# The last two experts of a hybrid decoder step: own tile first, register loads earlier, and a tile's final rows ahead of the last product

## The chip, the cores and the metric

One core of one Trainium2 chip runs the whole program. The metric is the device time in microseconds (us) of one execution. Engines are named as in the profile: PE (TensorE), PEld (its weight loads), DVE (VectorE), ACT (ScalarE), POOL (GpSimd), SP (SyncE, which here only issues DMAs). A "q" behind a name is that engine's instruction queue.

## The reference

One decoder layer over 512 prompt tokens and 8 sample tokens of width 1024. What matters here is its last part, a mixture of experts with top 2 of 32, and the final norm:

```
combine[t, e]  = weight of expert e for token t (two experts are not zero)
for e in range(32):
    a = t @ w_gate[e];  u = t @ w_up[e]                 # 1024 -> 512 each
    out += combine[:, e] * ((silu(a) * u) @ w_down[e])  # 512 -> 1024
x = x + out
y = x * rsqrt(mean(x * x) + eps) * final_norm_g
```

All values are 32-bit floats. The weights of an expert are 6 MB: gate and up in two pieces of 2 MB, down in one.

## The kernel before, in words

**Experts.** The tokens of an expert are taken in tiles of 64 rows. Each expert has one own tile, and some have a second one, which the program finds at run time: a table `xb` holds for each expert the range `x0` to `x1` of such further tiles, and each engine reads it into registers (`value_load`) and branches on it. `further` is the code of a second tile on each engine. In this input expert 30 has one second tile and expert 31 has none.

**One tile.** GpSimd gathers the 64 rows (`xg`, for second tiles `xxg`). PE transposes them (`x_T`), DVE scales them into `xgT` or `xxgT`, PE multiplies by gate and up (`gate_up`: gate into partitions 0 to 63 of a PSUM bank, up into 64 to 127), ACT takes the silu, DVE the product (`hh`, `xhh`), PE transposes it (`h_T`), ACT copies it, PE multiplies by the down weights (`down`), ACT and DVE copy the halves of the result out, and GpSimd scatters it to `y2_d` in memory. Even experts use `psA`, odd ones `psB`; a second tile uses the other one.

**Weights.** SP loads 2 MB units into a ring of ten slots in the order of `UNITS`. The semaphore `w_full[s]` says that slot `s` is full. The last units are (29, down), (30, gate/up 0), (30, gate/up 1), (30, down) and the three of expert 31.

**The end.** Expert 30's and 31's own tiles are not scattered: PE adds them by a matmul with `picks`, a matrix that holds each row's token and weight (`kept`). All other results come back from memory: once the second tile's scatter has landed (`rest_out`), SP reads `y2_d` (L412, two reads for each of five tiles of token rows, in `LAST_ORDER`), beside `x2_d`, which it asked for earlier (L405, after expert 29's down). Both count into `y_in[t]`. DVE adds them with the combine weights into `x2` (`add_rows`, two instructions for each tile), the four full tiles having 128 rows and one having 8. ACT squares and takes the root, DVE scales (`scaled`), SP stores.

**Order by hand.** Every engine works through its instructions as they are written. On PE, `tile_step(s)` does expert s's `gate_up`, expert s-1's `h_T`, the transposes of expert s+1 (`turn_rows`) and expert s-1's `down`. After `tile_step(29)` the rest is written out: `h_T` of expert 29, `turn_rows(31)`, three register loads, `turn_further` (the transposes of expert 30's second tile), `down` of expert 29, `further` for expert 30, then its own `gate_up`, then `gate_up` of expert 31 with `h_T` of expert 30 in its middle (`turn_h`), `down` of 30, `h_T` and `down` of 31, and the sums `rest` and `kept`. `rest(0)` waits for the first `add_rows`.

Of the kernel before, what the change touches and what calls it, by code (L numbers as in the profile page):

```python
# [22 lines left out]
NG, EPG, NE = 4, 8, 32  # L23
DE = 512
C = 64
NX = 2 * NTOK // C
# [14 lines left out]
def build(nc, a, o):  # L41
    f32, i32, bf16 = mybir.dt.float32, mybir.dt.int32, mybir.dt.bfloat16
    ALU, ACT, AX = mybir.AluOpType, mybir.ActivationFunctionType, mybir.AxisListType
    ctx = ExitStack()
    with ctx:
# [31 lines left out]
        def view(at, *shape):  # L77
            return at_word(ARENA + at, *shape)
# [62 lines left out]
        xgT = view(21504, 2, KD, C)  # L141
# [3 lines left out]
        sg, hh = gated, gated  # L145
# [17 lines left out]
        def as_bf16(v):  # L163
# [44 lines left out]
        xb = sb("xb", [1, NE + 1], i32)  # L208
# [7 lines left out]
        psA = ctx.enter_context(nc.psum_tensor("psA", [128, 4, 512], f32))  # L216
        psB = ctx.enter_context(nc.psum_tensor("psB", [128, 4, 512], f32))
# [38 lines left out]
        xgT_ps, xgT_ev, gu_ps, sg_rdy, h_done, hT_ps, hT_ev, dn_ps, y0_ev, y1_ev = map(  # L256
            sem, "xgT_ps xgT_ev gu_ps sg_rdy h_done hT_ps hT_ev dn_ps y0_ev y1_ev".split())
# [10 lines left out]
        LAST_ORDER = (0, 1, 2, 4, 3)  # L268
# [152 lines left out]
        def _(act):  # L421
# [181 lines left out]
            def further(x0, x1, other):  # L603

                with act.If(x0 < x1), act.Fori(x0, x1) as x:
                    act.wait_ge(xx_gu, x + 1)
                    A(xsg[64:128], other[0:64, 1, :], ACT.Silu).then_inc(xx_sg, 1)
                    act.wait_ge(xx_hT, x + 1)
                    A(xhT, other[:, 2, 0:256].rearrange("p (k c) -> p k c", k=4), ACT.Copy).then_inc(xx_hTev, 1)
                    act.wait_ge(xx_dn, x + 1)  # L610
                    A(xyst[0:C, 0:512], other[0:64, 0, :], ACT.Copy).then_inc(xx_y0, 1)
# [27 lines left out]
            tile_step(NE - 3, NE // 2 - 2, 1)  # L639
            tail(NE - 3, NE // 2 - 2, 1)  # L640
            x0, x1, x2_ = (act.value_load(xb[0:1, NE - 2 + k:NE - 1 + k], min_val=0, max_val=NX) for k in range(3))
            further(x0, x1, psB)
            act.wait_ge(gu_ps, NE - 1)
            A(sg[64:128, 0, :], psA[0:64, 1, :], ACT.Silu).then_inc(sg_rdy, 1)
            further(x1, x2_, psA)
            act.wait_ge(hT_ps, NE - 1)
            A(hT[:, 0, :, :], psA[:, 2, 0:256].rearrange("p (k c) -> p k c", k=4), ACT.Copy).then_inc(hT_ev, 1)
# [28 lines left out]
        def _(dve):  # L676
            V = nc.vector
# [380 lines left out]
            def tail(s, n_stored, u):  # L1058

                dve.wait_ge(dn_ps, s + 1)  # L1060
                stored(dve, n_stored, u)
                V.tensor_copy(yst[0:C, u, 512:1024], (psA, psB)[u][64:128, 3, :]).then_inc(y1_ev, 1)  # L1062
# [8 lines left out]
            def further(x0, x1, ps, other, turned=False):  # L1071

                with dve.If(x0 < x1), dve.Fori(x0, x1) as x:
                    if not turned:
                        further_xT(x, ps)
                    dve.wait_ge(xx_sg, x + 1)
                    V.tensor_tensor(xhh[0:64], xsg[64:128], other[64:128, 1, :], ALU.mult).then_inc(xx_h, 1)  # L1077
                    dve.wait_ge(xx_dn, x + 1)
                    V.tensor_copy(xyst[0:C, 512:1024], other[64:128, 0, :]).then_inc(xx_y1, 1)
                    if turned:  # L1080
                        with dve.If(x + 1 < x1):
                            further_xT(x + 1, ps)
# [53 lines left out]
            with dve.If(x0 < x1):  # L1136
                further_xT(x0, psA)
            tail(NE - 3, NE // 2 - 2, 1)
            further(x0, x1, psA, psB, turned=True)
            dve.wait_ge(y_out[0], 16 * (NE // 2 - 1))  # L1140
            picks_of(0).then_inc(picks_rdy, 1)
            dve.wait_ge(sg_rdy, NE - 1)
            V.tensor_tensor(hh[0:64, 0, :], sg[64:128, 0, :], psA[64:128, 1, :], ALU.mult).then_inc(h_done, 1)
            further(x1, x2_, psB, psA)
            dve.wait_ge(sg_rdy, NE)
            V.tensor_tensor(hh[0:64, 1, :], sg[64:128, 1, :], psB[64:128, 1, :], ALU.mult).then_inc(h_done, 1)

            def add_rows(t):
                r = ROWS[t]
# [5 lines left out]
                        link(ins)  # L1155
                ins.then_inc(f_acc, 1)

            for t in LAST_ORDER:
                add_rows(t)

            def add_kept(n, t):
# [183 lines left out]
        def _(pe):  # L1345
# [246 lines left out]
            def gate_up(out, xT, e, halfway=None):  # L1592
                for k in range(KD):
                    if k == 4 and halfway:
                        halfway()
                    unit, count = place_of(e, k // 4)
                    if k % 4 == 0:
                        pe.wait_ge(w_full[unit], count)
                    w = as8(unit)
                    mm(out[0:64], xT[:, k, :], w[:, k % 4, :], k == 0, k == KD - 1)  # L1600
                    ins = mm(out[64:128], xT[:, k, :], w[:, 4 + k % 4, :], k == 0, k == KD - 1)
                return ins
# [6 lines left out]
            def down(out, hT_, e):  # L1609
                unit, count = place_of(e, 2)  # L1610
                pe.wait_ge(w_full[unit], count)
                for k in range(4):
                    for h in range(2):
                        ins = mm(out[64 * h:64 * h + 64], hT_[:, k, :], as4(unit)[:, k, 512 * h:512 * h + 512], k == 0, k == 3)
                return ins
# [12 lines left out]
            def further(x0, x1, ps, other, e, n_xT, half_used=None, release=True, n_h=0, turned=False):  # L1628

                with pe.If(x0 < x1), pe.Fori(x0, x1) as x:  # L1630
                    if not turned:
                        turn_further(x, ps)
                    pe.wait_ge(xx_Tev, x + 1)
                    if n_h:
                        pe.wait_ge(h_done, n_h)
                    gate_up(other[:, 1, :], xxgT, e, (lambda: half_used(x + 1 >= x1)) if half_used else None).then_inc(xx_gu, 1)
                    if release:
                        with pe.If(x + 1 >= x1):
                            pe.drain().then_inc(gu_used, 1)
                    wait_before(xx_h, x + 1)  # L1640
                    h_T(other[:, 2, :], xhh[0:64]).then_inc(xx_hT, 1)
                    pe.wait_ge(xx_hTev, x + 1)
                    pe.wait_ge(xgT_ev, n_xT)
                    down(other[:, 0, :], xhT, e).then_inc(xx_dn, 1)
                    pe.wait_ge(xx_y0, x + 1)
                    pe.wait_ge(xx_y1, x + 1)
                    if turned:
                        with pe.If(x + 1 < x1):
                            turn_further(x + 1, ps)
# [6 lines left out]
            def tile_step(s, before=True, split=False):  # L1656

                u = s % 2
                ps, other = (psA, psB)[u], (psA, psB)[1 - u]
                pe.wait_ge(xgT_ev, s + 1)  # L1660
                if split:
                    x0, x1 = bounds[s:s + 2]

                def half_used(none_left):
                    with pe.If(none_left):
                        pe.drain().then_inc(gu_half, 1)

                gate_up(ps[:, 1, :], xgT[:, u], s, (lambda: half_used(x0 >= x1)) if split else None).then_inc(gu_ps, 1)
                if before:
                    wait_before(h_done, s)  # L1670
                    h_T(other[:, 2, :], hh[0:64, 1 - u, :]).then_inc(hT_ps, 1)
                turn_rows(s + 1)
                if before:
                    pe.wait_ge(hT_ev, s)
                    down(other[:, 3, :], hT[:, 1 - u], s - 1).then_inc(dn_ps, 1)
                if not split:
                    x0 = pe.value_load(xb[0:1, bass.ds(s, 1)], min_val=0, max_val=NX)
                    x1 = pe.value_load(xb[0:1, bass.ds(s + 1, 1)], min_val=0, max_val=NX)
                with pe.If(x0 >= x1):
                    pe.drain().then_inc(gu_used, 1)  # L1680
                further(x0, x1, ps, other, s, s + 2, half_used if split else None)
# [12 lines left out]
            ins.then_inc(cw_ps, 1)  # L1694
            tile_step(1, split=True)
            pe.wait_ge(picks_rdy, 1)
            for s in range(2, NE - 2):
                tile_step(s)
            pe.wait_ge(h_done, NE - 2)
            h_T(psB[:, 2, :], hh[0:64, 1, :]).then_inc(hT_ps, 1)  # L1700
            turn_rows(NE - 1)
            x0, x1, x2_ = (pe.value_load(xb[0:1, NE - 2 + k:NE - 1 + k], min_val=0, max_val=NX) for k in range(3))
            pe.wait_ge(xgT_ev, NE - 1)
            with pe.If(x0 < x1):
                turn_further(x0, psA)
            pe.wait_ge(hT_ev, NE - 2)
            down(psB[:, 3, :], hT[:, 1], NE - 3).then_inc(dn_ps, 1)
            further(x0, x1, psA, psB, NE - 2, NE, release=False, turned=True)
            gate_up(psA[:, 1, :], xgT[:, 0], NE - 2).then_inc(gu_ps, 1)
            pe.wait_ge(xgT_ev, NE)  # L1710
            further(x1, x2_, psB, psA, NE - 1, NE, release=False, n_h=NE - 1)

# [96 lines left out]
```

## Time and profile before

| | |
|---|---|
| time, median of 3 runs | 778.76 us (777.37 to 778.86) |
| profiled execution, span from first to last instruction | 778.7 us |
| PE busy | 671.1 us (86%) |
| DVE busy | 272.6 us (35%) |
| ACT busy | 160.8 us (21%) |
| HBM read | 235.65 MB, 327 GB/s over the span |

The shares are of the whole span. The loop over the experts, from about 230 us to 705 us, reads weights at about 400 GB/s; the change touches the 85 us after it, where PE, the last reads and DVE take turns.

### The profile page before, as it was taken

The page shows a single profiled execution, that of the slowest core. Times are in us where ns is not written, and L with a number is a line of the kernel's source. Part 1 is how long each engine was busy: PE and PEld are TensorE (multiplying, and loading weights), DVE is VectorE, ACT ScalarE, POOL GpSimd, SP SyncE. Part 2 cuts the span into 40 slices and gives each one's busy share as a digit, 9 for nine tenths or more (in the row PEclk, how much of TensorE's full clock was granted, in tenths as well). Part 3 has the DMA queues.
Part 4 walks back from the last instruction along what each step waited for, and adds up shares of the span by engine and source line. Part 5 has one row for each costly group of instructions (what it writes and reads, how often), then busy time and mean ns, then how long its engine had stood idle before and what let it go on. Part 6 is the DMA issues. An engine that isn't in the chain of part 4 may idle for free.

```text
span 778.7 us, 9754 instructions
## 1 busy us (share of the span) xinstructions
PE 671.1 (86%) x3294; PEld 332.2 (43%) x3294; DVE 272.6 (35%) x558; ACT 160.8 (21%) x314; POOL 89.3 (11%) x159
## 2 busy tenths in 40 slices
PE   6999989999997799999799996867767688788895
PEld 2488878954556433333233332322222232223231
DVE  7798994284476312111112111111111111112047
ACT  3677410421513011111101110101000011001023
POOL 4100000000000111112021211111111111120000
PEclk9999999999996999999999999999999999998998
DMA  9422017378218899999999999999999999999972
GB/s 332 179 109 109 1 54 279 113 301 380 86 54 298 328 361 370 414 386 413 402 417 400 415 411 410 418 401 408 412 392 407 405 414 412 407 389 418 382 268 109
DMA packets 29575, 246.56 MB, mean 317 GB/s; under 512 B 6578, under 2 KB 7090, under 8 KB 16592
## 3 DMA queue, kind: packets, MB, share of 16 engines
q1 hardware_dynamic: 22784, 233.95, 74.9%
q0 software_dynamic: 5280, 8.20, 3.1%
q10 hardware_dynamic: 1456, 3.62, 1.2%
q8 instruction: 43, 0.70, 0.4%
q14 instruction: 12, 0.10, 0.0%
HBM read 235.65 MB, written 19.20 MB: 327 GB/s over the span
## 4 chain that ended last, share of the span: by engine, by line
PE 49%; DMA 33%; DVE 8%; issue 3%; ACT 3%; PEldq 2%; PEld 0%; SPq 0%; POOLq 0%; DVEq 0%; ACTq 0%; POOL 0%
DMA mem<-in_w_down 29%; PE psA L1347 27%; PE psB L1347 21%; DVE mem L687 4%; DMA mem<-hn_d,mem 2%; DMA hn_d<-mem 2%; PEldq L1680 1%; ACT mem L628 1%; DVE mem L826 1%; PE psA L1352 1%; DVE mem L838 1%; ACT front_c L617 1%; DMA mem<-in_w_vb 1%; DVE mem L868 0%; ACT mem L670 0%
## 5 line engine op out<-in xcount | busy, mean ns | idle before, releaser
L1347 PE MATMUL psA<-mem 128*64 128x512 f32 (+8 forms) x1380 | 324.6, 529 | 49.6 <-DMA mem<-in_w_gu 18.0
L1347 PE MATMUL psB<-mem 128*64 128x512 f32 (+6 forms) x1242 | 276.9, 541 | 35.9 <-DMA mem<-in_w_gu 16.9
L1347 PEld LDWEIGHTS psA<-mem 128*64 128x64 f32 (+4 forms) x1380 | 154.7, 157 | 200.3 <-issue 166.9
L1347 PEld LDWEIGHTS psB<-mem 128*64 128x64 f32 (+2 forms) x1242 | 117.5, 154 | 177.1 <-issue 149.0
L687 DVE TENSOR_TENSOR mem<-mem 128x512 f32<-128x512 f32 (+20 forms) x116 | 64.6, 569 | 24.2 <-ACT mem L534 20.1
L1254 POOL DMA_INDIRECT y_d<-front_c,mem x30 | 27.5, 917 | 298.5 <-DVE front_c L1062 298.5
L1087 DVE TENSOR_TENSOR front_c<-front_c,psA 64x512 f32<-64x512 f32 x15 | 10.3, 690 | 130.2 <-ACT front_c L617 130.2
L1087 DVE TENSOR_TENSOR front_c<-front_c,psB 64x512 f32<-64x512 f32 x15 | 10.3, 690 | 129.5 <-ACT front_c L617 129.5
L1249 POOL DMA_INDIRECT mem<-hn_d,mem x34 | 33.6, 987 | 101.4 <-DMA hn_d<-mem 71.9
L617 ACT ACTIVATE front_c<-psA 64x512 f32<-64x512 f32 x15 | 8.8, 589 | 136.4 <-PE psA L1347 136.4
L617 ACT ACTIVATE front_c<-psB 64x512 f32<-64x512 f32 x15 | 8.8, 589 | 124.3 <-PE psB L1347 124.3
L1062 DVE COPY front_c<-psA 64x512 f32<-64x512 f32 x15 | 10.4, 693 | 57.6 <-PE psA L1347 57.6
L1062 DVE COPY front_c<-psB 64x512 f32<-64x512 f32 x15 | 10.4, 693 | 51.2 <-PE psB L1347 51.2
L1352 PE MATMUL psA<-ident,mem 64*128 64x64 f32 (+2 forms) x200 | 19.1, 239 | 5.8 <-DMA mem<-hn_d,mem 2.9
L631 ACT ACTIVATE front_c<-psA 64x512 f32<-64x512 f32 x15 | 8.9, 591 | 73.0 <-PE psA L1347 73.0
L631 ACT ACTIVATE front_c<-psB 64x512 f32<-64x512 f32 x15 | 8.9, 591 | 68.5 <-PE psB L1347 68.5
L1352 PEld LDWEIGHTS psA<-ident,mem 64*128 64x128 f32 (+2 forms) x200 | 16.4, 142 | 9.8 <-issue 5.4
L1352 PE MATMUL psB<-ident,mem 64*128 64x64 f32 (+1 forms) x152 | 13.5, 228 | 3.0 <-DVE mem L1077 3.0
L687 DVE TENSOR_TENSOR mem<-psB,mem 128x512 f32<-128x512 f32 (+2 forms) x23 | 15.0, 705 | 3.1 <-PE psB L1347 3.1
L687 DVE TENSOR_TENSOR mem<-psA,tiny 128x512 f32<-128x512 f32 x18 | 12.4, 692 | 9.0 <-PE psA L1352 8.6
L1352 PEld LDWEIGHTS psB<-ident,mem 64*128 64x128 f32 (+1 forms) x152 | 11.7, 139 | 6.6 <-issue 6.6
L1347 PE MATMUL psB<-ident 128*128 128x128 f32 x66 | 11.5, 344 | 2.8 <-DVE mem L1022 1.4
(230 smaller groups left out, 382.1 us busy)
## 6 DMA issues: line engine op xcount, KB each, us to landing
mem<-in_w_gu SPq DMA_DIRECT2D x64, 2048.0 KB, 36.6
mem<-in_w_down SPq DMA_DIRECT2D x32, 2048.0 KB, 41.1
mem<-in_w_out SPq DMA_DIRECT2D x2, 2048.0 KB, 8.2
y_d<-mem SPq DMA_DIRECT2D x1, 4096.0 KB, 11.7
mem<-y_d SPq DMA_DIRECT2D x8, 512.0 KB, 9.1
mem<-in_x_T SPq DMA_DIRECT2D x8, 260.0 KB, 8.8
mem<-in_w_vb SPq DMA_DIRECT2D x8, 256.0 KB, 8.9
mem<-in_x_prompt SPq DMA_DIRECT2D x4, 512.0 KB, 11.1
```

The costliest lines, as they stand in the source:

```text
L617: A(sg[64:128, u, :], ps[0:64, 1, :], ACT.Silu).then_inc(sg_rdy, 1)
L628: A(hT[:, u, :, :], ps[:, 2, 0:256].rearrange("p (k c) -> p k c", k=4), ACT.Copy).then_inc(hT_ev, 1)
L631: A(yst[0:C, u, 0:512], ps[0:64, 3, :], ACT.Copy).then_inc(y0_ev, 1)
L687: return V.tensor_tensor(out, x, y, op)
L826: V.tensor_copy(*u_copy(ql, e, 1))
L838: ins = V.scalar_tensor_tensor(v[:, hs], v[:, hs], st[0:r, 44 + 4 * t + h:45 + 4 * t + h], gmg[0:r, hs], ALU.mult, ALU.mult)
L1062: V.tensor_copy(yst[0:C, u, 512:1024], (psA, psB)[u][64:128, 3, :]).then_inc(y1_ev, 1)
L1087: V.tensor_tensor(hh[0:64, u, :], sg[64:128, u, :], ps[64:128, 1, :], ALU.mult).then_inc(h_done, 1)
L1249: return G.indirect_dma_start(out=dst, out_offset=None, in_=hn2_d[:, :], in_offset=bass.IndirectOffsetOnAxis(ap=rows_ap, axis=0), bounds_c ...
L1254: return G.indirect_dma_start(out=y2_d[:, :], out_offset=bass.IndirectOffsetOnAxis(ap=rows_ap, axis=0), in_=src, in_offset=None, bounds_ch ...
L1347: return nc.tensor.matmul(out, lhsT, rhs, start=start, stop=stop, skip_group_check=True)
L1352: return nc.tensor.transpose(out, in_, ident[b0:b0 + p, b0:b0 + p])
```

## The change

On PE, expert 30's own `gate_up` now stands ahead of the `gate_up`, `h_T` and `down` of its second tile, and ACT's silu and DVE's product of the own tile stand ahead of those of the second tile too. The three register loads of PE that stood between `turn_rows(31)` and `turn_further` now stand ahead of `tile_step(29)`. On DVE the first of the five `add_rows` now stands ahead of the wait for expert 31's silu and its product.

```diff
@@ ACT
             x0, x1, x2_ = (act.value_load(xb[0:1, NE - 2 + k:NE - 1 + k], min_val=0, max_val=NX) for k in range(3))
-            further(x0, x1, psB)
             act.wait_ge(gu_ps, NE - 1)
             A(sg[64:128, 0, :], psA[0:64, 1, :], ACT.Silu).then_inc(sg_rdy, 1)
+            further(x0, x1, psB)
             further(x1, x2_, psA)
@@ DVE
             tail(NE - 3, NE // 2 - 2, 1)
+            dve.wait_ge(sg_rdy, NE - 1)
+            V.tensor_tensor(hh[0:64, 0, :], sg[64:128, 0, :], psA[64:128, 1, :], ALU.mult).then_inc(h_done, 1)
             further(x0, x1, psA, psB, turned=True)
             dve.wait_ge(y_out[0], 16 * (NE // 2 - 1))
             picks_of(0).then_inc(picks_rdy, 1)
-            dve.wait_ge(sg_rdy, NE - 1)
-            V.tensor_tensor(hh[0:64, 0, :], sg[64:128, 0, :], psA[64:128, 1, :], ALU.mult).then_inc(h_done, 1)
             further(x1, x2_, psB, psA)
-            dve.wait_ge(sg_rdy, NE)
-            V.tensor_tensor(hh[0:64, 1, :], sg[64:128, 1, :], psB[64:128, 1, :], ALU.mult).then_inc(h_done, 1)
...
-            for t in LAST_ORDER:
+            add_rows(LAST_ORDER[0])
+            dve.wait_ge(sg_rdy, NE)
+            V.tensor_tensor(hh[0:64, 1, :], sg[64:128, 1, :], psB[64:128, 1, :], ALU.mult).then_inc(h_done, 1)
+            for t in LAST_ORDER[1:]:
                 add_rows(t)
@@ PE
-            for s in range(2, NE - 2):
+            for s in range(2, NE - 3):
                 tile_step(s)
+            x0, x1, x2_ = (pe.value_load(xb[0:1, NE - 2 + k:NE - 1 + k], min_val=0, max_val=NX) for k in range(3))
+            tile_step(NE - 3)
             pe.wait_ge(h_done, NE - 2)
             h_T(psB[:, 2, :], hh[0:64, 1, :]).then_inc(hT_ps, 1)
             turn_rows(NE - 1)
-            x0, x1, x2_ = (pe.value_load(xb[0:1, NE - 2 + k:NE - 1 + k], min_val=0, max_val=NX) for k in range(3))
             pe.wait_ge(xgT_ev, NE - 1)
             with pe.If(x0 < x1):
                 turn_further(x0, psA)
             pe.wait_ge(hT_ev, NE - 2)
             down(psB[:, 3, :], hT[:, 1], NE - 3).then_inc(dn_ps, 1)
+            gate_up(psA[:, 1, :], xgT[:, 0], NE - 2).then_inc(gu_ps, 1)
             further(x0, x1, psA, psB, NE - 2, NE, release=False, turned=True)
-            gate_up(psA[:, 1, :], xgT[:, 0], NE - 2).then_inc(gu_ps, 1)
             pe.wait_ge(xgT_ev, NE)
             further(x1, x2_, psB, psA, NE - 1, NE, release=False, n_h=NE - 1)
```

On PE, before, behind the eight matmuls of expert 29's `down` (slot 9) come the second tile of expert 30 (slots 0, 1, then 2) and then its own `gate_up` into `psA` (slots 0 and 1 again). Each row here is one matmul of the program, and the trace shows two records for each.

```order
L1347 MATMUL psB<-mem 64x512 [waits w_full9,hT_ev]
...
L1347 MATMUL psB<-mem 64x512 [waits w_full0,xx_Tev]
...
L1347 MATMUL psB<-mem 64x512 [waits w_full1]
...
L1352 MATMUL psB<-ident,mem 128x64 [waits xx_h,slot_rdy]
...
L1347 MATMUL psB<-mem 64x512 [waits w_full2,xgT_ev,xx_hTev]
...
L1347 MATMUL psA<-mem 64x512 [waits w_full0]
...
L1347 MATMUL psA<-mem 64x512 [waits w_full1]
...
L1347 MATMUL psB<-mem 64x512 [waits w_full3]
```

The same place of the changed program (its lines are one higher):

```order
L1348 MATMUL psB<-mem 64x512 [waits w_full9,hT_ev]
...
L1348 MATMUL psA<-mem 64x512 [waits w_full0]
...
L1348 MATMUL psA<-mem 64x512 [waits w_full1]
...
L1348 MATMUL psB<-mem 64x512 [waits w_full0,xx_Tev]
...
L1348 MATMUL psB<-mem 64x512 [waits w_full1]
...
L1353 MATMUL psB<-ident,mem 128x64 [waits xx_h,slot_rdy]
...
L1348 MATMUL psB<-mem 64x512 [waits w_full2,xgT_ev,xx_hTev]
...
L1348 MATMUL psB<-mem 64x512 [waits w_full3]
```

The 16 matmuls into `psA` moved from behind the second tile to ahead of it. `gate_up` of expert 31 (slot 3) now follows the second tile directly.

On DVE, before, the end of the program; L1146 is the product of expert 31 and L1152 is `add_rows`:

```order
L1125 TENSOR_SCALAR front_c<-front_c,tiny 64x520 [waits y_out0]
L1143 TENSOR_TENSOR front_c<-front_c,psA 64x512 [waits sg_rdy]
...
L1146 TENSOR_TENSOR front_c<-front_c,psB 64x512 [waits sg_rdy]
L1152 SCALAR_TENSOR_TENSOR mem<-mem 128x1024 [waits y_in0]
L1152 SCALAR_TENSOR_TENSOR mem<-mem 128x1024 [waits dve_step]
L1152 SCALAR_TENSOR_TENSOR mem<-mem 128x1024 [waits y_in1]
```

The same place of the changed program, where L1158 is the product of expert 31 and L1150 is `add_rows`:

```order
L1125 TENSOR_SCALAR front_c<-front_c,tiny 64x520 [waits y_out0]
...
L1150 SCALAR_TENSOR_TENSOR mem<-mem 128x1024 [waits y_in0]
L1150 SCALAR_TENSOR_TENSOR mem<-mem 128x1024 [waits dve_step]
L1158 TENSOR_TENSOR front_c<-front_c,psB 64x512 [waits sg_rdy]
L1150 SCALAR_TENSOR_TENSOR mem<-mem 128x1024 [waits y_in1]
```

The product of expert 31 moved behind a wait for `y_in[0]`, that is for the first rows read back from memory. The product of expert 30 (L1143) left this place for one ahead of the second tile's.

## Rows read from the trace of the kernel before

**Rows 1.** The chain that ended last, in order of time: start us, us, what.

```profile
658.81 45.89 DMA mem<-in_w_down
...
712.51 13.22 PE psB L1347 x48
...
757.32 7.08 PE psA L1347 x16
```

**Rows 2.** Timeline of PE: start us, us, instructions, [idle before <- releaser].

```profile
709.21 0.65 PE L1352 MATMUL psB<-ident,mem 64*128 64x64 f32 x8
711.43 1.09 PE L1352 MATMUL psA<-ident,mem 64*128 64x64 f32 x8 [1.56 <-DVE mem L687]
712.45 13.26 PE L1347 MATMUL psB<-mem 128*64 128x512 f32 x48
...
728.12 5.35 PE L1347 MATMUL psB<-mem 128*64 128x512 f32 x16 [0.47 <-ACT mem L609]
734.87 7.09 PE L1347 MATMUL psA<-mem 128*64 128x512 f32 x32 [1.41 <-DVE mem L1079]
...
752.73 0.46 PE L1352 MATMUL psB<-ident,front_c 64*128 64x64 f32 x4
753.66 3.65 PE L1347 MATMUL psB<-mem 128*64 128x512 f32 x16 [0.47 <-ACT mem L652]
757.25 1.98 PE L1347 MATMUL psA<-mem,ident 128*128 128x512 f32 x4
```

**Rows 3.** Line L1702, PE's register loads: duration ns min/median/max, first and last start.

```profile
L1702 PEldq TENSOR_LOAD <-xb x3: 297/301/303, 709.2 to 710.4; - x3
```

**Rows 4.** Timeline of SP's DMA issues: start us, us, what.

```profile
677.84 0.80 SPq L327 DMA_DIRECT2D mem<-in_w_gu  x2
...
718.93 5.67 SPq L405 DMA_DIRECT2D mem<-x_d  x5
741.11 5.22 SPq L412 DMA_DIRECT2D mem<-y_d  x10
```

**Rows 5.** Single DMAs in order of issue: KB, us to landing.

```profile
mem<-in_w_gu SPq DMA_DIRECT2D x1, 2048.0 KB, 36.7
...
mem<-in_w_gu SPq DMA_DIRECT2D x1, 2048.0 KB, 41.5
...
mem<-x_d SPq DMA_DIRECT2D x1, 512.0 KB, 27.5
...
mem<-y_d SPq DMA_DIRECT2D x1, 512.0 KB, 4.9
...
mem<-y_d SPq DMA_DIRECT2D x1, 512.0 KB, 9.0
```

**Rows 6.** Timeline of POOL: the second tile's scatter, and the mark behind its landing.

```profile
735.07 0.89 POOL L1254 DMA_INDIRECT y_d<-mem  x1 [13.62 <-DVE mem L1079]
740.99 0.09 POOL L1341 MEMSET mem<- 64x1 int32 x1 [5.04 <-DMA y_d<-mem]
```

**Rows 7.** Timeline of DVE at the end.

```profile
750.03 0.69 DVE L1146 TENSOR_TENSOR front_c<-front_c,psB 64x512 f32<-64x512 f32 x1 [6.72 <-ACT front_c L649]
750.75 12.87 DVE L1152 SCALAR_TENSOR_TENSOR mem<-mem 128x1024 f32<-128x1024 f32 x10
763.54 0.15 DVE L1173 RECIPROCAL tiny<-tiny 128x1 f32<-128x1 f32 x1
...
765.89 0.16 DVE L1173 RECIPROCAL tiny<-tiny 128x1 f32<-128x1 f32 x1 [0.87 <-ACT tiny L672]
```

**Rows 8.** Stretches: us, busy PE, PEld, DVE, ACT, POOL, granted PE clock, DMA share, GB/s.

```profile
711.00:712.00 1.00, 0.57 (x6) 0.60 (x7) 0.12 (x1) 0.00 (x0) 0.30 (x2) 0.59 1.12 475
...
717.00:718.00 1.00, 1.00 (x4) 0.24 (x3) 0.00 (x0) 0.00 (x0) 0.00 (x0) 0.50 0.96 410
...
741.00:742.00 1.00, 1.00 (x8) 0.38 (x6) 0.00 (x0) 0.00 (x0) 0.09 (x1) 1.00 0.46 180
...
757.00:758.00 1.00, 1.00 (x4) 0.49 (x3) 0.96 (x2) 0.61 (x2) 0.00 (x0) 1.00 0.12 49
```

## The prediction

> **What bounds the kernel now.** I read the chain of waits first. Up to 704.7 us it is weight transfers, and from 712.5 it is PE almost without a break, to the two sums in PSUM that end at 764.4 [rows 1]. So behind the expert loop the end is set by PE's order. The timeline of PE shows what it does there [rows 2]. Transposes end at 709.86 and the next begin at 711.43, an idle 1.56. Expert 29's `down` (16 records) and the second tile's `gate_up` (32) run from 712.45 to 725.7. The second tile's `down` starts at 728.12 and ends at 733.5. Expert 30's own `gate_up` starts at 734.87, and from there PE runs on to the sums, with only 0.47 of idle. DVE's timeline gives the other half: the product of expert 31 is ready at 750.72, two microseconds before PE transposes it at 752.73, and the ten `add_rows` follow without a pause from 750.75 to 763.6 [rows 2, 7]. The last view is the DMAs. The reads of `y2_d` are issued from 741.11, once the second tile's scatter (735.07) has landed (740.99) [rows 4, 6]. The second of them, 0.3 later, lands after 9.0, which is 750.45 [rows 5]. DVE starts `add_rows` at 750.75, so the first read pair is hardly early at all. Nothing waits for it before, but the change makes expert 31's product wait for it.
>
> **Part one, the register loads.** PE's three loads run from 709.2 to 711.0 [rows 3], and the transposes start at 711.43. Without them the sequencer is 1.8 earlier (709.6), so the transposes follow the ones before at 709.9 and take 0.65 instead of 1.09 [rows 2]. Expert 29's `down` starts near 710.6, not 712.45. At their new place, ahead of expert 29's `gate_up`, PE waits for a weight transfer (the loop is bound by those, as the chain says), so they cost nothing; without this cover they would cost the same 1.8 there.
>
> Before, the granted clock falls to 0.59 within 711 to 712 and is 0.50 at 717 to 718 [rows 8], the 1.2 GHz level, after that idle 1.56. `down` therefore takes until SP sees it at 718.93 [rows 4], 6.5, where 16 records at 2.4 GHz take 3.5 (3.65 with the last one's tail) [rows 2]. With the idle gone I take it that the level holds: `down` ends at 714.1. That would be 4.8 sooner.
>
> **Part two, most of this isn't cashed.** Expert 30's `gate_up` needs two weight units. Issued at 677.84 and 0.4 later, they land after 36.7 and 41.5 [rows 4, 5], at 714.5 and 719.7. So its first half runs 714.6 to 718.1, PE idles 1.6, and its second half ends at 723.2. If `down` had stayed slow (ending 717.1), the second half would end at 724.1, only 0.9 later. Then the second tile: `gate_up` 6.9 (32 records) to 730.1; silu, product, transposes and copy 2.4, as before (725.7 to 728.12), to 732.5; `down` 3.5 to 736.0, or 5.35 to 737.9 if it starts at the lower level as before [rows 2]. Before it ended at 733.5. The own tile's 6.9 of work is now ahead of the scatter, and the gains give back 4.4 of it. Scatter and mark move from 735.07 and 740.99 to 737.6 and 743.5 [rows 6], and the reads of `y2_d` from 741.1 to 743.6, 2.5 later.
>
> **Does the first read pair land later?** Row first: a lone look at the two y rows (4.9 and 9.0) [rows 5] suggests a duration that moves with the issue: 743.6 + 9.35 = 752.95. But the fourth read of `x2_d`, issued by 720.5, lands only after 27.5, at 748.0 [rows 5], and the DMA share is 0.46 at 741 to 742, when no y data has moved yet [rows 8]: some of the DMA engines still have a backlog then. From 748.0 to 750.45 is 2.45, about what 1 MB takes at 400 GB/s. So the pair waits for the backlog, and an issue up to about 746 lands at 750.45 all the same. I take 750.45.
> The Trainium skill says the same of the count (DMA: Bandwidth & Descriptors, "Why a DMA increments its semaphore by 16 and not by 1"): the engines of one DMA finish independently and the semaphore counts them. By that, 4.9 would be early engines' counts and 9.0 the slowest; the sum is then 750.45, where the plain duration gives 752.95.
>
> **Part three, DVE's new order.** PE goes on to expert 31's `gate_up` at 736.0 + 1.4 (the wait before 734.87 [rows 2]) = 737.4, with 6.9 and 0.4 of transposes to 744.7, and expert 30's `down` to 748.2. That is 4.6 sooner than before (752.8). Then it needs expert 31's product. DVE stands in `add_rows` of the first tile: 750.45, two instructions of 1.29 (12.87 for ten) to 753.0, then 0.69 for the product to 753.75 [rows 7]. Queued behind that wait are this product and, behind it, PE's transposes, ACT's copy and `down` of expert 31. PE transposes at 753.9 instead of 752.73, and `down` starts at 754.8 instead of 753.66 [rows 2]: **+1.15**. The 4.6 gained are spent waiting.
>
> PE has then been idle for 5.7 us, more than three times the 1.56 behind which the level fell before. So I expect expert 31's `down` to start at 1.2 GHz. What that costs is bounded by two rows: 5.35 against 3.65, or 1.7, and 6.5 against 3.5, or 3.0 [rows 2, 4]. I take **+2.2**, nearer the first, since the transposes before it are four and not eight. The lower bound is nothing, if the level should hold. The skill's rule that an idle TensorE's default is the throttled clock, which activity releases (TensorE: Matmul & The Clock Gate, "The HAM clock gate") speaks against this change too: by it the sum has this term, and without it the sum ends at 779.9.
>
> **The sum.** Everything behind `down` of expert 31 is as before: it ended at 757.25, and the span 21.45 later. The other four `add_rows` end at 753.75 + 4 x 2.57 = 764.0 instead of 763.6, but the first scaling, which stood behind them at 763.54 [rows 7], now has to wait for PE's sum anyway. So 778.7 + 1.15 + 2.2 = **782.1**. The span 778.7 is practically the median of the three runs, 778.76. A difference below 0.2% (1.6 us) can't be told from no change.
>
> **Rivals.**
> *The reads move with their issue.* For it: nothing in the rows shows the same read with less ahead of it. Against: the landing of the fourth x read. Then expert 31's product comes 2.5 later still: 784.6. Chance 0.13.
> *PE is slower before the scatter.* The idle 1.6 between the two weight units or the 1.5 for the silu drops the level, which costs 1.7 each: the second tile's `down` ends at 739.4, reads go out at 747.0, and land at 751.9 with the 4.9 of the fastest count. 1.4 more: 783.5. Chance 0.07.
> *The level holds, or comes back at once.* Only the 1.15 stays: 779.9, no measurable change. The idle time speaks against it. Chance 0.10.
> *Faster: the read pair is there when PE is.* PE could take the product at 748.2. If the pair landed early, `down` of expert 31 would end up to 4.5 sooner, and the end would then hang on DVE's ten additions, 0.9 ahead of now (DVE's idle 0.87 before the second scaling [rows 7]): 777.8. It breaks even where the pair lands 3.35 sooner, at 747.1. That is 3.5 behind its issue, less than the 4.9 of the fastest count, and ahead of the x reads. Chance 0.05.
> The likeliest case, product held by the first read pair and `down` at the lower level, has 0.65.
>
> **How the numbers follow.** The predicted time is that case's, 782.1. Its own bounds are 778.7 + 1.15 + 1.7 = 781.5 and + 3.0 = 782.9. The range takes in the held level below (779.9) and the moved reads above (784.6): 779.8 to 784.8. Slower holds the likeliest case and the first two rivals, 0.85; within 0.2% is 0.10; faster 0.05.
>
> **What the changed profile would show.** Expert 29's `down` starts near 710.6 at clock 1.00. PE idles about 1.6 for a gate/up unit between its two halves. The second tile's `down` ends near 736 and the reads of `y2_d` go out near 743.6. `add_rows` starts alone near 750.5, with two instructions, before the product of expert 31. PE is idle for 5 to 6 us before the transposes of expert 31, and the granted clock is 0.50 behind them. I am wrong if the first `add_rows` starts after 752 or before 748, if PE's long idle isn't there, or if the clock stays at 1.00 through it.

## The result and the profile after

| | before | changed |
|---|---|---|
| median of 13 runs | 779.78 us (777.37 to 784.55) | 785.99 us (783.06 to 788.61) |
| span of the profiled execution | 778.7 us | 783.7 us |
| ratio of the runs | | 1.007, 95% interval 1.0052 to 1.0088 |

The change costs 0.7%, or 5.5 us (4.1 to 6.9); the two medians themselves differ by 6.2. The profiled span grew by 5.0. It was forecast slower, by 3.35 us, and the time of 785.99 lies above the range's 784.8. The distance of 3.9 us from the forecast 782.1 has three parts. The sum, which was made from a span, missed the changed kernel's span by 1.6. A device time is 1.7 longer than its span (785.44 for 783.7), and I compared the two as if they were one. And the profiled execution is 0.55 below the median.

The chain of waits of the changed kernel, in order of time (start us, us, what), now leaves PE and goes out to memory and back:

```profile
675.10 44.87 DMA mem<-in_w_gu
...
720.02 3.65 PE psA L1348 x16
723.67 6.89 PE psB L1348 x32
...
732.94 5.37 PE psB L1348 x16
...
739.89 6.02 DMA y_d<-mem
...
746.68 4.88 DMA mem<-y_d
...
751.59 1.29 DVE mem L1150
...
754.22 0.70 DVE front_c L1158
...
756.13 6.20 PE psB L1348 x16
762.33 7.08 PE psA L1348 x16
```

Read it downwards: expert 30's second weight unit, its own `gate_up` and the second tile's, that tile's `down`, its scatter, the first reads of `y2_d`, the first `add_rows`, only then the product of expert 31 (L1158), and its `down`. In [rows 1] all of this was one stretch of PE. PE's timeline shows the same (last: idle before and what ended it):

```profile
711.59 0.68 PE L1353 MATMUL psA<-ident,mem 64*128 64x64 f32 x8 [0.80 <-DMA mem<-hn_d,mem]
712.20 3.65 PE L1348 MATMUL psB<-mem 128*64 128x512 f32 x16
715.68 3.60 PE L1348 MATMUL psA<-mem 128*64 128x512 f32 x16
720.02 3.65 PE L1348 MATMUL psA<-mem 128*64 128x512 f32 x16 [0.73 <-DMA mem<-in_w_gu]
723.50 7.04 PE L1348 MATMUL psB<-mem 128*64 128x512 f32 x32
732.04 0.43 PE L1353 MATMUL psB<-ident,mem 64*128 64x64 f32 x4 [1.50 <-DVE mem L1077]
732.94 5.35 PE L1348 MATMUL psB<-mem 128*64 128x512 f32 x16 [0.47 <-ACT mem L609]
740.09 3.65 PE L1348 MATMUL psB<-mem 128*64 128x512 f32 x16 [1.80 <-issue]
...
754.97 0.69 PE L1353 MATMUL psB<-ident,front_c 64*128 64x64 f32 x4 [3.81 <-DVE front_c L1158]
756.13 6.20 PE L1348 MATMUL psB<-mem 128*64 128x512 f32 x16 [0.47 <-ACT mem L652]
762.26 1.98 PE L1348 MATMUL psA<-mem,ident 128*128 128x512 f32 x4
```

Beside [rows 2]: expert 29's `down` takes 3.65 instead of 6.5, expert 31's `gate_up` starts at 740.09 (at 741.78 before), and then PE idles 3.81 for L1158. `down` of 31 starts at 756.13 instead of 753.66 and takes 6.20 instead of 3.65. Those two, 2.47 and 2.55, are the whole 5.0: the sums start at 762.26 instead of 757.25, 5.01 later, and nothing behind them changed. DVE's end, beside [rows 7]:

```profile
751.59 2.60 DVE L1150 SCALAR_TENSOR_TENSOR mem<-mem 128x1024 f32<-128x1024 f32 x2 [12.08 <-DMA mem<-y_d]
754.22 0.69 DVE L1158 TENSOR_TENSOR front_c<-front_c,psB 64x512 f32<-64x512 f32 x1
...
767.54 0.16 DVE L1174 RECIPROCAL tiny<-tiny 128x1 f32<-128x1 f32 x1 [2.20 <-ACT tiny L672]
```

DVE now idles 12.08 for the reads, with expert 31's silu done since 748.4 (ACT L649, 747.77 and 0.59), and 2.20 before the first scaling, which it reached without idle before. The stretches beside [rows 8] (after the busy times of the five engines stand granted clock, DMA share and GB/s):

```profile
736.00:737.00 1.00, 1.00 (x4) 0.24 (x2) 0.00 (x0) 0.00 (x0) 0.00 (x0) 0.50 0.72 299
...
754.00:755.00 1.00, 0.03 (x1) 0.03 (x1) 0.94 (x3) 0.00 (x0) 0.00 (x0) 0.73 1.04 418
...
758.00:759.00 1.00, 1.00 (x6) 0.37 (x4) 1.00 (x1) 0.00 (x0) 0.00 (x0) 0.50 0.89 356
```

The second tile's `down` is at 0.50 at 736. Later the level falls at 754 to 755, at the end of the idle time, and `down` of 31 runs at 0.50.

### The profile page after: what moved, and what is told of

Its sections match the earlier page's. It is cut to its first block, busy times and chain, and to the rows that moved or that the text cites. A ratio compares the mean times of both kernels' runs of the same rounds, so it can differ in the third digit from the quotient of the medians.

```text
span 783.7 us, 9754 instructions
## 1 busy us (share of the span) xinstructions
PE 671.7 (86%) x3294; PEld 331.7 (42%) x3294; DVE 272.3 (35%) x558; ACT 160.6 (20%) x314; POOL 89.1 (11%) x159
## 4 chain that ended last, share of the span: by engine, by line
PE 45%; DMA 36%; DVE 9%; issue 3%; ACT 3%; PEldq 2%; PEld 0%; SPq 0%; POOLq 0%; ACTq 0%; POOL 0%; DVEq 0%
DMA mem<-in_w_down 27%; PE psA L1348 25%; PE psB L1348 19%; DMA mem<-in_w_gu 6%; DVE mem L687 4%; PEldq L1681 2%; DMA mem<-hn_d,mem 1%; DMA y_d<-mem 1%; DVE mem L826 1%; DMA mem<-y_d 1%; ACT mem L628 1%; DVE mem L838 1%; DMA mem<-in_w_vb 1%; DVE mem L868 0%; ACT front_c L617 0%
## 5 line engine op out<-in xcount | busy, mean ns | idle before, releaser
L1348 PE MATMUL psA<-mem 128*64 128x512 f32 (+8 forms) x1380 | 318.9, 521 | 49.2 <-DMA mem<-in_w_gu 22.2
L1348 PE MATMUL psB<-mem 128*64 128x512 f32 (+6 forms) x1242 | 281.9, 550 | 38.5 <-DMA mem<-in_w_down 11.1
L1348 PEld LDWEIGHTS psA<-mem 128*64 128x64 f32 (+4 forms) x1380 | 151.5, 154 | 197.7 <-issue 160.9
L1062 DVE COPY front_c<-psB 64x512 f32<-64x512 f32 x15 | 10.4, 693 | 55.9 <-PE psB L1348 55.9
L1062 DVE COPY front_c<-psA 64x512 f32<-64x512 f32 x15 | 10.4, 693 | 52.0 <-PE psA L1348 52.0
L1150 DVE SCALAR_TENSOR_TENSOR mem<-mem 128x1024 f32<-128x1024 f32 (+1 forms) x10 | 12.6, 1280 | 12.5 <-DMA mem<-y_d 12.3
L687 DVE TENSOR_TENSOR mem<-psA,tiny 128x512 f32<-128x512 f32 x18 | 12.4, 691 | 10.4 <-PE psA L1353 8.3
```

What stands on the lines that cost most here:

```text
L687: return V.tensor_tensor(out, x, y, op)
L1150: ins = V.scalar_tensor_tensor(x2[0:r, t, :], yin[0:r, 2 * t + j, :], cw[0:r, j, t:t + 1], x2[0:r, t, :], ALU.mult, ALU.add)
L1348: return nc.tensor.matmul(out, lhsT, rhs, start=start, stop=stop, skip_group_check=True)
```

## The experiments

Theory 1: the loss is expert 31's product, queued on DVE behind the read-back, and expert 31's `down` at the lower clock behind PE's idle. Theory 2: it is expert 30's own tile ahead of the scatter, since everything read back comes later. Each ratio is against the kernel before on the same chip, and each profile is one execution of the kernel.

**The changed kernel again**, as the yardstick.

> The changed kernel once more, as the yardstick of this chip for the three runs beside it. Both theories: 1.005 to 1.009 times the kernel before, as in the 13 runs (1.007). In its profile the first add_rows starts at about 751.6 and expert 31's down takes about 6.2 us; if the idle ahead of it falls elsewhere against the clock's changes, down may take anything from 5.3 to 6.9.

Ratio 1.0069 (1.0046 to 1.0091). First `add_rows` at 753.30 with the reads issued at 748.28, `down` of 31 6.03 long: the same picture, 1.7 later from the expert loop on. The 751.6 of the expectation was that of another execution.

**DVE's old order at the end.** The edit against the changed kernel:

```diff
-            add_rows(LAST_ORDER[0])
             dve.wait_ge(sg_rdy, NE)
             V.tensor_tensor(hh[0:64, 1, :], ...).then_inc(h_done, 1)
-            for t in LAST_ORDER[1:]:
+            for t in LAST_ORDER:
                 add_rows(t)
```

> The changed kernel with DVE's old order at the end: expert 31's product, then the five add_rows. Theory 1 (the loss is expert 31's product waiting for the read-back, and its down at the lower clock behind that idle): the product comes at about 748.5, PE never idles long, down of 31 takes 3.7 and ends near 755.5, and the end hangs on DVE's ten additions from 751.6 to 764.5, 0.2 later than the kernel before: ratio 0.999 to 1.002, some 5 us faster than the changed kernel. Theory 2 (expert 30's own gate_up ahead of the scatter costs its time by itself, since all rows come back later): only the 1.2 us of the product's wait come back, ratio 1.004 to 1.006.

Ratio 1.001 (0.9992 to 1.0027), apart from the yardstick's interval. This one edit takes back the measurable loss. PE's and DVE's timelines (two fences, same kernel):

```profile
733.70 0.43 PE L1352 MATMUL psB<-ident,mem 64*128 64x64 f32 x4 [1.50 <-DVE mem L1077]
734.60 3.65 PE L1347 MATMUL psB<-mem 128*64 128x512 f32 x16 [0.47 <-ACT mem L609]
...
751.99 3.65 PE L1347 MATMUL psB<-mem 128*64 128x512 f32 x16 [0.47 <-ACT mem L652]
```

```profile
748.35 0.69 DVE L1157 TENSOR_TENSOR front_c<-front_c,psB 64x512 f32<-64x512 f32 x1 [8.89 <-ACT front_c L649]
752.12 5.16 DVE L1150 SCALAR_TENSOR_TENSOR mem<-mem 128x1024 f32<-128x1024 f32 x4 [3.08 <-DMA mem<-y_d]
...
765.39 0.15 DVE L1173 RECIPROCAL tiny<-tiny 128x1 f32<-128x1 f32 x1
```

The product is ready at 749.0, in the time in which DVE has nothing else to do, `down` of 31 starts at 751.99 and takes 3.65. The end hangs on DVE, whose additions end at 765.4.

**DVE's new order alone**, on the kernel before.

```diff
-            dve.wait_ge(sg_rdy, NE)
-            V.tensor_tensor(hh[0:64, 1, :], ...).then_inc(h_done, 1)
...
-            for t in LAST_ORDER:
+            add_rows(LAST_ORDER[0])
+            dve.wait_ge(sg_rdy, NE)
+            V.tensor_tensor(hh[0:64, 1, :], ...).then_inc(h_done, 1)
+            for t in LAST_ORDER[1:]:
                 add_rows(t)
```

> The kernel before with only DVE's new order at the end (first add_rows, then expert 31's product); PE and ACT as before. Theory 1: the read pair lands at about 750.5, the product ends at 753.8, PE's transposes of 31 come 1.1 later than before with an idle of 1.1 us in front of them; the end moves by 1.1, or by 2.8 to 4 if the clock falls behind it: ratio 1.0015 to 1.005. Theory 2 (the cost is the own tile ahead of the scatter): no cost here beyond the 1.1, ratio 1.000 to 1.0015.

Ratio 1.0032 (1.0012 to 1.0052), in theory 1's range; the interval's lower end still touches theory 2's. PE in this execution was 2 us earlier than in [rows 2], so its idle is 3.01, not 1.1, and `down` is slow:

```profile
753.76 0.46 PE L1353 MATMUL psB<-ident,front_c 64*128 64x64 f32 x4 [3.01 <-DVE front_c L1158]
754.70 5.35 PE L1348 MATMUL psB<-mem 128*64 128x512 f32 x16 [0.47 <-ACT mem L652]
```

**PE's idle filled**, on the changed kernel.

```diff
             down(psA[:, 3, :], hT[:, 0], NE - 2).then_inc(dn_ps, 1)
+            for k in range(14):
+                mm(psA[:, 0, 0:128], ident[:, :], ident[:, :], True, True)
             pe.wait_ge(h_done, NE)
```

> The changed kernel with 14 small matmuls (128 columns, into a bank that nothing reads any more) in PE's idle between expert 30's down and expert 31's transposes, some 3 us. They change no result. Theory 1, its clock part: the clock stays at 1.00, down of 31 takes 3.7 instead of 6.2, the end comes 2.5 sooner than the changed kernel: ratio 1.003 to 1.0045. Rival (the clock isn't what costs, or the fill doesn't hold it): as the changed kernel, 1.006 to 1.008.

Ratio 1.0037 (1.0021 to 1.0054), against the yardstick's 1.0069. The intervals touch, but the rows decide:

```profile
752.82 3.39 PE L1348 MATMUL psA<-ident 128*128 128x128 f32 x28
756.65 0.46 PE L1353 MATMUL psB<-ident,front_c 64*128 64x64 f32 x4 [0.43 <-DVE front_c L1158]
757.58 3.65 PE L1348 MATMUL psB<-mem 128*64 128x512 f32 x16 [0.47 <-ACT mem L652]
```

PE needs the product as late as in the yardstick (756.65 and 756.69), and `down` takes 3.65 instead of 6.03: the clock part is 2.4 to 2.6 us.

**Only the loads moved**, on the kernel before (the edit is the three `value_load` of PE, as in the change).

> The kernel before with only PE's three register loads moved ahead of expert 29's gate_up. Theory 1 (the end hangs on the read pair and DVE's ten additions, not on PE): down of 29 starts some 1.8 sooner, PE reaches its sums 2 to 4 us sooner, the reads go out sooner but the first pair still lands near 750.5 of that span, behind the reads of x; DVE's additions don't move, and only the 0.9 of idle after them goes: ratio 0.998 to 1.000. Rival (PE's order sets the end): all of the 2.5 to 4 us come through, ratio 0.995 to 0.997.

Ratio 0.9981 (0.9964 to 0.9999), in theory 1's range, with an interval that reaches into the rival's. Its profile isn't the one that was pictured, so it doesn't tell the two apart: PE came to its sums at 756.94, 0.3 sooner than before and not 2 to 4. The second tile's `down` took 5.29, and PE idled 1.28 ahead of 712.6, for the second tile's gathered rows. Their gather was issued at 703.42 here and at 698.73 in the profile of before:

```profile
712.62 0.68 PE L1352 MATMUL psA<-ident,mem 64*128 64x64 f32 x8 [1.28 <-DMA mem<-hn_d,mem]
```

**Only the own tile first**, on the kernel before; ACT's silu and DVE's product of the own tile move with it, loads and DVE's end stay as before. The edit on PE:

```diff
             down(psB[:, 3, :], hT[:, 1], NE - 3).then_inc(dn_ps, 1)
+            gate_up(psA[:, 1, :], xgT[:, 0], NE - 2).then_inc(gu_ps, 1)
             further(x0, x1, psA, psB, NE - 2, NE, release=False, turned=True)
-            gate_up(psA[:, 1, :], xgT[:, 0], NE - 2).then_inc(gu_ps, 1)
```

> The kernel before with only expert 30's own gate_up, silu and product ahead of its second tile; loads and DVE's end as before. Theory 1: the scatter and the reads go out 4 to 6 us later than before (near 746 to 748), past the end of the backlog, so the first pair lands 5.0 behind its issue, at 751 to 753, and DVE's additions end 1 to 2.5 later than before: ratio 1.001 to 1.004. Rival (the order by itself is free): 0.999 to 1.001.

Ratio 1.0022 (1.0005 to 1.0038). So theory 2 has a part too, 1.7 us: without the earlier loads the reads went out at 749.88 in the profiled execution (span 782.7), the first `add_rows` started at 755.02, and DVE's additions, now the bound, ended at 768.5. With the earlier loads (the old-order run above) none was measurable; that run's interval, 0.9992 to 1.0027, doesn't exclude one of this size.

**Both of PE's gaps filled**, on the changed kernel: the 14 matmuls, and in `further`, ahead of the wait for the product:

```diff
+                    if turned:
+                        for k in range(5):
+                            mm(ps[:, 0, 0:128], ident[:, :], ident[:, :], True, True)
                     wait_before(xx_h, x + 1)
```

> The changed kernel with both of PE's gaps filled by small matmuls: the 14 of the run before, and 5 more while the second tile's silu and product are taken. They change no result. If the lower clock of the second tile's down is what made the scatter and the reads 2 us later than forecast, that down takes 3.7 instead of 5.35, the reads go out near 744.5, the first pair lands near 750 to 750.5, and the end comes about 1 to 1.5 sooner than with one fill: ratio 1.0015 to 1.003. If the fills don't reach the clock there, as with one fill: 1.003 to 1.005.

Ratio 1.0017 (1.0 to 1.0034). The second tile's `down` took 3.65, the reads went out at 745.01 and the first `add_rows` started at 750.76, as expected. But the run with DVE's old order had 3.65 for that `down` without any fill, so that the fill did it isn't shown.

**The 8-row tile's additions given to GpSimd**, on the kernel with the loads moved:

```diff
-            for t in LAST_ORDER:
+            for t in (0, 1, 2, 3):
                 add_rows(t)
...
+            pool.wait_ge(y_in[4], 48)
+            for j in range(2):
+                v = yin[0:NS, 8 + j, :]
+                link(tt(v, v, cw[0:NS, j, 4:5].to_broadcast([NS, D]), ALU.mult))
+                ins = tt(x2[0:NS, 4, :], x2[0:NS, 4, :], v, ALU.add)
```

> The kernel with only the loads moved, and in addition the additions of the 8-row tile given to GpSimd, so DVE has eight instead of ten at the end (2.6 us less). Theory 1 (from the first read pair on the end hangs on DVE's additions, once PE is early): the end comes 1.5 to 3 us sooner than before, held then by the last read pair at 758.8: ratio 0.996 to 0.998. Rival (PE or the reads set the end): 0.999 to 1.001.

Ratio 1.0021 (1.0001 to 1.004), a miss for theory 1. DVE's timeline and GpSimd's give the reason:

```profile
750.76 15.32 DVE L1152 SCALAR_TENSOR_TENSOR mem<-mem 128x1024 f32<-128x1024 f32 x8 [3.78 <-DMA mem<-y_d]
```

```profile
756.41 11.87 POOL L1201 TENSOR_TENSOR mem<-mem 8x1024 f32<-8x1024 f32 x4 [16.09 <-DMA mem<-y_d]
```

Eight additions took 15.32 where ten took 12.87 [rows 7]; the longest was 3364 ns against 1285. The five that began ahead of GpSimd's start kept their 1.28; the three behind it took 2.8, 3.4 and 2.8, while GpSimd's instructions of 2.5 to 3.2 us ran. The Trainium skill states this (SBUF — State Buffer, "SBUF: two separate sides"): the port pair that the two engines share is an exclusive lock for a whole instruction, against DVE instructions with two inputs in SBUF; the trace agrees with its 3364 ns. PE and the first read pair were early enough for the gain, so the miss leaves theory 1's bound (DVE's additions) standing: they got longer and the kernel slower.

**Loads moved and one fill** (the 5 matmuls), on the kernel before.

> The kernel before with the three loads moved and 5 small matmuls while the second tile's silu and product are taken (they change no result), so that its down keeps the full clock. Theory 1: PE reaches the sums 3 to 4 us sooner than before, the reads go out near 740.3, but the first pair still lands at 750.5 to 751, since the reads ahead of it in the queue end at 748; DVE's ten additions follow without a pause and only the idle of 0.9 behind them is gone: ratio 0.997 to 0.9995. Rival (PE sets the end): 0.995 to 0.9965.

Ratio 0.9998 (0.9981 to 1.0016). The point lies just above theory 1's range and far from the rival's: no gain is shown. PE now waits for DVE (0.93 ahead of the last sum), and in the profiled execution the reads went out at 742.86 and the additions from 752.96 to 765.8 had no more to give.

**The small tile read and added first**, on top of that kernel, and then alone on the kernel before (the counts that DVE and PE wait for follow the new order):

```diff
+        READ_ORDER = (4, 0, 1, 2, 3)
...
-            for t in LAST_ORDER:
+            for t in READ_ORDER:
                 for c in range(2):
...
-            for t in LAST_ORDER:
+            for t in READ_ORDER:
                 add_rows(t)
```

> As the loads-and-fill kernel, and in addition the 8-row tile is read back and added first, not fourth. Its rows are 64 KB and land just behind the reads of x, near 748 to 749, when DVE still waits for the first full pair; its two additions take 2.6 us that lay behind 750.5 before. Theory 1 (the end hangs on the first full pair and the additions queued behind it): up to 2.2 us more than the loads-and-fill kernel, ratio 0.994 to 0.9965, held then by the last pair's landing at 758.8. Rival (the full pairs' landings set everything, or the small reads land as late as the full ones): as without it, 0.997 to 0.9995.

Ratio 0.9974 (0.9956 to 0.9992), clear of 1, and the lowest ratio of all. But the point lies in the rival's range and not in theory 1's, and the interval overlaps those of the loads alone and of the run below, so which part of the edit gives the gain isn't shown. The ten additions start at 749.39 and end at 761.96:

```profile
749.39 12.65 DVE L1153 SCALAR_TENSOR_TENSOR mem<-mem 8x1024 f32<-8x1024 f32 x10 [2.34 <-DMA mem<-y_d]
```

> The kernel before with only the 8-row tile read back and added first. Theory 1: expert 31's product is only ready at 750.7, so DVE can't start the small tile's additions before that, nothing is gained, and PE's first sum waits for the second pair of additions (at 755.9, still ahead of its 757.3): ratio 0.999 to 1.001. Rival (the order of the additions is worth something by itself): 0.996 to 0.998.

Ratio 0.9983 (0.9964 to 1.0002), between theory 1's range and the rival's, and not clear of no change. Its profile shows expert 31's product ready at 745.8 and the additions starting at 747.94: PE had kept its clock in this execution, so the expectation's 750.7 wasn't met and the reordering could pay. How often that happens isn't settled.

## Why the prediction was right and wrong

The mechanism held: expert 31's product behind the read-back, PE idle for it, `down` of 31 at the lower clock. Two steps of the sum failed. The second tile's `down` was put at 3.5 and took 5.35, which with two smaller delays sent the reads out past the backlog, so that the product's wait was 2.47 and not 1.15. And the base of the sum was a span, taken for a device time.

**Register loads: the gain came, the cover did not.** Expert 29's `down` held the full clock, 3.65. But the weight wait under which I had put the loads wasn't there in this execution. The unit had landed at 694.3, while PE was still busy until 695.0, and the loads, from 695.4 to 697.2, were what expert 29's `gate_up` waited for. It starts like this before, in the changed kernel, and in the run with DVE's new order alone, where the loads hadn't moved:

```profile
693.97 8.78 PE L1347 MATMUL psB<-mem 128*64 128x512 f32 x32 [3.09 <-DMA mem<-in_w_gu]
```

```profile
697.57 7.09 PE L1348 MATMUL psB<-mem 128*64 128x512 f32 x32 [2.59 <-issue]
```

```profile
695.24 7.27 PE L1348 MATMUL psB<-mem 128*64 128x512 f32 x32 [0.54 <-issue]
```

That is 2.0 for the loads, near the 1.8 that I had named for the case without cover. Later waits hid it: PE still idled 0.80 ahead of the second tile's transposes, for their gathered rows, and 0.73 for the gate/up unit. The gather was issued at 702.85 and took 8.6, in the profile of before at 698.73 and 8.9. The loads hadn't hidden it there, and moving them didn't delay it: with DVE's new order alone it was issued at 702.57 too, and PE idled 2.13. So `down` started at 712.20, not 710.6.

**The gate/up unit: right.** The second half started at 720.02, when the unit landed (forecast 719.7), behind an idle of 0.73 instead of 1.6.

**The second tile's `down`: mis-sized, and the first cause of the miss.** I took 3.5, with 5.35 as a rival at 0.07. It took 5.35, ended at 738.3 instead of 736.0, and the reads went out at 746.31, not 743.6. Of these 2.7, 1.85 is the lower clock, 0.44 the later start of `down`, and 0.4 the scatter, which took 6.3 to its mark instead of 5.9 [rows 6]. That rival gave 783.5, and the span came out at 783.7: its path is the one that was taken, though only the second of its two gaps lowered the level. With identical code up to there the old-order run had 3.65. Four of the five profiled executions that had the gap with the own tile ahead and no fill in it (the changed kernel twice, the run with the long idle filled, and own tile first alone) had 5.35. The low level was the likely case, and I had weighed it as the rare one.

**When the first read pair lands: the mechanism right, its margin used up.** All runs that read a full tile first (a landing is an issue plus its time to landing):

| kernel | reads issued | fourth read of `x2_d` lands | first pair lands | behind its issue | behind the x read |
|---|---|---|---|---|---|
| GpSimd additions | 740.35 | 748.0 | 750.7 | 10.4 | 2.7 |
| before | 741.11 | 747.8 | 750.5 | 9.4 | 2.7 |
| only the loads | 741.40 | 748.7 | 751.4 | 10.0 | 2.7 |
| DVE's new order alone | 742.13 | 747.7 | 750.4 | 8.2 | 2.7 |
| loads and one fill | 742.86 | 750.1 | 752.9 | 10.1 | 2.9 |
| two fills | 745.01 | 748.1 | 750.7 | 5.7 | 2.7 |
| changed | 746.31 | 747.9 | 751.6 | 5.3 | 3.6 |
| DVE's old order | 746.35 | 749.4 | 752.1 | 5.8 | 2.7 |
| long idle filled | 748.02 | 749.7 | 753.2 | 5.2 | 3.6 |
| changed again | 748.28 | 749.6 | 753.3 | 5.0 | 3.7 |
| own tile first alone | 749.88 | 749.1 | 755.0 | 5.1 | 5.9 |

One rule gives all eleven landings within 0.2: the later of 2.7 behind the x read and 5.1 behind the pair's own issue. For the changed kernel the margin therefore ended at 747.9 + 2.7 - 5.1 = 745.5, not at my 746, and the issue at 746.31 was past it. The old-order run issued just as late and lost nothing by it, since its x read landed at 749.4. Of the 1.14 by which the first `add_rows` started after 750.45, the late issue is 0.9 and the x read 0.2. (I had read the fourth x read as landing at 748.0; [rows 4, 5] give 747.75, and so 2.7 for the pair behind it instead of 2.45.) Single DMAs of the changed kernel show the short landing, where [rows 5] had 9.0 for the second read:

```profile
mem<-y_d SPq DMA_DIRECT2D x1, 512.0 KB, 4.0
...
mem<-y_d SPq DMA_DIRECT2D x1, 512.0 KB, 4.9
```

By the Trainium skill (DMA: Bandwidth & Descriptors, "Why a DMA increments its semaphore by 16 and not by 1") the engines of one DMA finish independently and the semaphore counts them. The traces fit that: the two landings of the pair were 4.4 apart with a backlog ahead (746.0 and 750.5 before) and 1.3 apart with little ahead (750.3 and 751.6 here).

**DVE's wait ahead of expert 31's product: right in kind, 2.47 instead of 1.15.** Of the 1.3 between, 1.14 is the later read pair and 0.2 the transposes at the lower clock (0.69 for 0.46). PE's idle ahead of it was 3.81, not 5 to 6, as PE itself came to it at 751.15 and not at 748.2.

**`down` of expert 31 at the lower clock: right, 2.55 instead of 2.2**, inside its bounds of 1.7 to 3.0. The filled run showed it by taking it away.

Of my signs of being wrong, the first `add_rows` after 752, the profiled execution keeps clear by 0.4 (751.59); the same kernel's second profile doesn't (753.30, in a span 1.6 longer).

The sum of the two differences, in the product's wait and in `down`, is 1.7, and 782.1 + 1.7 is the span 783.7 within rounding. The rest of the miss is the base: as a device time the forecast would have been 783.8, an estimate from 782.1 and the 1.7 between 785.44 and 783.7.

## What to carry to other kernels

On an engine that works in order, an instruction that waits for memory belongs behind every short one that another engine needs: a 0.69 us product behind a read-back cost 2.5 us, and as much again in PE's clock. Before a step is put ahead of a store, look at who reads that store back, and whether other transfers still cover the delay; here they covered it for some 4 us, from 741.1 to 745.5, and 0.8 past that cost 0.9. And where several tiles are added as they land, reading the smallest first can start a waiting engine early (at 749.39 here); that it pays by itself isn't shown.

## What the runs showed of the hardware that I had not expected

GpSimd's instructions on 8 rows slow DVE's on 128 rows: 1285 ns became up to 3364 ns. The same gap ahead of the same 16 matmul records (1.5, 0.43 busy, 0.47) is followed by 5.29 to 5.35 us in six profiled executions and by 3.65 in four, with both lengths among kernels of identical code up to there, and 13 runs of the kernel before span 777.4 to 784.6 us, more than the change itself. Small matmuls of 3.39 us in an idle of 3.8 to 4.3 kept the granted clock at 1.00, with `down` at 3.65 in both kernels that had them, against 5.35, 6.03 and 6.20 in the three with an idle of 3.0 to 3.8.
